# One engine instead of two makes the weights' remainders in the steps of the recurrence's scan

## The chip, the cores and the metric

The kernel runs on one core of one Trainium2 chip. The metric is the device time of the whole program in microseconds (us). Five engines of the core matter here, each with its own queue of instructions that runs in order: TensorE (PE in the profile) multiplies matrices, VectorE (DVE) and GpSimd (POOL) do elementwise work, ScalarE (ACT) does elementwise functions, and SyncE (SP) issues the transfers. They wait for each other by semaphores.

## The reference, cut to what matters

Two layers of an encoder over x of (1, 256, 2048) in float32. Each layer:

```python
xn   = rms_norm(x, pre_norm[layer])
proj = xn @ w_in[layer]                     # q, k, v, gates of three mixers, merge gates
ya = dilated_attention(...) * silu(a_gate)
ob, _ = banded_window_attention(...)        # yb = ob * silu(b_gate)
yc = hgrn2_bidirectional(c_q, c_ff, c_fb, c_i, c_gate, lb_all[layer], hgrn_norm[layer])
y = g0 * (ya @ w_branch_a) + g1 * (yb @ w_branch_b) + g2 * (yc @ w_branch_c)
x = x + rms_norm(y @ w_out[layer], post_norm[layer])
```

The third mixer is a gated linear recurrence in both directions, S_t = diag(f_t) S_(t-1) + k_t v_t^T and o_t = S_t^T q_t, for 8 heads. It needs the running sums of log f over time.

## The kernel before, in words

**The stream of weights.** All weights of both layers come as 368 tiles of 128 x 2048 float32 (1 MB each), one per step g, 184 steps a layer. Float32 accuracy comes from splitting: w = w_hi + w_lo and x = x_hi + x_lo, and PE adds three products, w_hi x_hi, w_hi x_lo and w_lo x_hi, of 8 matmuls each. ACT makes w_hi (a rounded copy, line 487), and then DVE and POOL make w_lo = raw - w_hi (line 490) side by side: DVE columns 0 to 1279 (`SPLIT = 1280`), POOL columns 1280 to 2047. In step s each of them works on the tile of step s + 2. PE does the two products with w_hi (`hi_pass`), then small products of the mixers, then the one with w_lo (`lo_pass`), for which it waits for both engines:

```python
pe.wait_ge(lo_dve, g)
pe.wait_ge(lo_pool, g)
```

w_hi has three buffers, so ACT makes the w_hi of step s + 2 only once PE has finished step s - 1.

**The recurrence** is cut into four units of two heads each, one after another. Unit u begins at step REC[u] (80, 95, 110 and 125 of each layer), and its levels l = 0 to 7 begin at step REC[u] + 7, one level a step. Within a level the work goes round four engines:

- ACT makes two decays with Exp (lines 860 and 862), once POOL has scanned the level before and DVE has used the decays before.
- POOL, in levels 0 to 6, scans: three operations on running sums (lines 622, 623, 625), once the decays of the level are there. The code puts its w_lo of the step ahead of them.
- DVE, after its w_lo of the step, takes over the product of an earlier level from PE (COPY_PREDICATED, line 1095) and multiplies q by the decay (line 1100).
- PE makes the level's products ("side" in the profile), two levels at once in every second step, between hi_pass and lo_pass.

In step REC[u] + 15 PE makes the last of them, DVE takes it over (line 1103), and behind lo_pass PE makes the unit's output, for which it waits for that copy. Transposes (line 958) and the gating of other branches (lines 1190, 1199, 1209, 1256) run on DVE in the same steps, as written out by the code.

Lines of the steps in question: `lo(g)` of POOL at 585, of DVE at 890, the loop of POOL with the scan at 602 to 625, `lo_pass` at 1312.

Of the kernel before, what the change touches and what calls it, by code (L numbers as in the profile page):

```python
# [36 lines left out]
TILE = QK * CW  # L37
# [20 lines left out]
LEVELS = 8  # L58
# [20 lines left out]
NSTEPS = len(STEPS)  # L79
# [26 lines left out]
REC = [TURN_B[1] + 2 + 15 * u for u in range(4)]  # L106
FIRST_LEVEL = 7
# [15 lines left out]
TOTAL = DEPTH * NSTEPS  # L123
# [15 lines left out]
def build(nc, W, X, X_TURNED, CONST, MASKS, LMASKS, PAR, POST, OUT):  # L139
# [4 lines left out]
    with ExitStack() as ctx:  # L144
# [3 lines left out]
        def sem(name):  # L148
            return ctx.enter_context(nc.semaphore(name))
# [142 lines left out]
        hi_ready, lo_dve, lo_pool = sem("hi_ready"), sem("lo_dve"), sem("lo_pool")  # L292
# [17 lines left out]
        for u in range(4):  # L310
            g, j = u // 2, 2 * (u % 2)
# [9 lines left out]
        def split_at(s):  # L321

            return TURN_AT.get(s - 2)
# [165 lines left out]
        def w_lo_of(eng, g, cols):  # L489
            return eng.tensor_tensor(w_lo[:, g % LANDING, cols], raw[:, g % LANDING, cols], w_hi[:, g % ROUNDED, cols].bitcast(F32),  # L490
                                     ALU.subtract)

        DVE_COLS, POOL_COLS = slice(0, SPLIT), slice(SPLIT, TILE)

        def evacuated(eng, S, c):

            if c in TURNED:
                eng.wait_ge(S.staged, TURNED.index(c) + 1)
            else:
                eng.wait_ge((S.acc_free0, S.acc_free1)[c % 2], len([x for x in range(c % 2, c + 1, 2) if x not in TURNED]))  # L500

        with nc.Block() as block:
# [75 lines left out]
            def _(pool):  # L578
                count = [0]

                def link(ins):
                    count[0] += 1
                    ins.then_inc(pool_chain, 1)
                    pool.wait_ge(pool_chain, count[0])

                def lo(g):

                    pool.wait_ge(hi_ready, g)
                    w_lo_of(pool, g, POOL_COLS).then_inc(lo_pool, 1)

                def power(dst, src, mean):

                    n = src.shape[1]
                    link(pool.tensor_scalar(dst, src, mean, EPS, ALU.mult, ALU.add))
                    return pool.tensor_tensor(dst, dst, half_neg[:, :].broadcast_to([P, n]), ALU.pow)
# [3 lines left out]
                for layer in range(DEPTH):  # L599
                    S = of_layer[layer]  # L600
                    for s in range(NSTEPS):
                        if layer == 0 and s == 0:
                            lo(1)
                        g = layer * NSTEPS + s + 2
                        if s < NSTEPS - 1 and g < TOTAL:
                            lo(g)
                        if s == 3:

                            pool.wait_ge(S.x_squared, 2)
                            link(power(x_rstd, x_sumsq, 1.0 / D))  # L610
                            pool.tensor_scalar(half_rstd, x_rstd, 0.5, None, ALU.mult).then_inc(S.x_rstd_ready, 1)
                        for u in range(4):
                            l = s - REC[u] - FIRST_LEVEL
                            if 0 <= l < LEVELS - 1:

                                pool.wait_ge(S.decays, LEVELS * u + l + 1)
                                pb_lo, _ = halves(PI[:, 0], l)
                                _, pf_up = halves(PI[:, 1], l)
                                rf_lo, _ = halves(RX[:, 0], l)
                                _, rb_up = halves(RX[:, 1], l)  # L620
                                n, L = 512 >> (l + 1), 1 << l
                                pool.tensor_tensor(rf_lo, rf_lo, pf_up[:, :, L - 1:L].broadcast_to([P, n, L]), ALU.subtract)  # L622
                                link(pool.tensor_tensor(rb_up, rb_up, pb_lo[:, :, 0:1].broadcast_to([P, n, L]), ALU.subtract))  # L623
                                grown = crossed(PI, 0, 512 + L, l)
                                pool.tensor_tensor(grown, grown, crossed(PI, L, 511, l, step=0), ALU.add).then_inc(S.scanned, 1)  # L625
                            if s == REC[u] + FIRST_LEVEL + 9:

                                pool.wait_ge(S.rec_squared, u + 1)
                                link(power(rec_rstd, rec_sq, 1.0 / HD))
                                by_tile = lambda v: v.rearrange("p (h m) -> p h m", m=MT)  # L630
                                pool.tensor_tensor(by_tile(rec_rstd), by_tile(rec_rstd),
                                                   x_rstd[:, None, :].broadcast_to([P, 2, MT]),
                                                   ALU.mult).then_inc(S.rec_rstd_ready, 1)
                        c = ENDS.get(s - 1)
                        if c is not None and CHUNKS[c][0] == "z_c":
                            j = CHUNKS[c][1]
                            pool.wait_ge(S.gated, 8 + j + 1)
                            part = y[:, :, j * CW:(j + 1) * CW]
                            pool.tensor_tensor(part, part, stage[:, :, :], ALU.add).then_inc(S.summed, 1)
                    for m in range(MT):  # L640

                        pool.wait_ge(S.out_summed, m + 1)
                        pool.tensor_tensor(rstd[:, m:m + 1], sumsq[:, m:m + 1], half_neg[:, :], ALU.pow).then_inc(S.out_rstd, 1)
                        if m == 0 and layer + 1 < DEPTH:
                            lo((layer + 1) * NSTEPS + 1)
# [236 lines left out]
            def _(dve):  # L882
# [7 lines left out]
                def lo(g):  # L890

                    dve.wait_ge(hi_ready, g)
                    w_lo_of(dve, g, DVE_COLS).then_inc(lo_dve, 1)

                def out_scaled(layer, i, m):

# [99 lines left out]
                for layer in range(DEPTH):  # L996
                    S = of_layer[layer]
                    g = layer * NSTEPS
# [40 lines left out]
                    for s in range(3, NSTEPS):  # L1039
# [133 lines left out]
                        n = split_at(s)  # L1173
# [60 lines left out]
                        for k in range(2):  # L1234
                            n = TURN_AT.get(s - k)
# [39 lines left out]
            def _(pe):  # L1275
# [36 lines left out]
                def lo_pass(s, halves_):  # L1312

                    g = layer * NSTEPS + s
                    c, q = STEPS[s]
                    if g:
                        pe.wait_ge(lo_dve, g)
                        pe.wait_ge(lo_pool, g)
                    for t in range(QK):
                        if g == 0:  # L1320
                            pe.wait_ge(w0_lo, t + 1)
                        w = w_lo[:, s % LANDING, t * CW:(t + 1) * CW]
                        for m in halves_:
                            ins = mm(acc[acc_of(layer, c)][:, m * CW:(m + 1) * CW], lhs(c, QK * q + t)[0][:, m * P:(m + 1) * P], w,
                                     start=False, stop=(q == CHUNKS[c][2] // QK - 1 and t == QK - 1))
                    return ins
# [234 lines left out]
```

## Time and profile before

| | |
|---|---|
| time, median of 3 runs | 2150.15 us (2149.91 to 2150.84) |
| the profiled execution | 2148.14 us, of which span 2146.3 us |
| granted TensorE clock | 0.999 of full speed |
| PE busy | 2130.7 us of the span, 99% |
| DVE busy | 1563.1 us, 73% |
| POOL busy | 1246.6 us, 58% |
| ACT busy | 1062.1 us, 49% |
| w_lo on POOL, 367 times | 1016.6 us, 2.77 us each |
| w_lo on DVE, 371 times | 613.6 us, 1.66 us each |

The span runs from the first to the last instruction; the 1.8 us between it and the time lie around it. A busy PE streams matmuls back to back, and PE's starts, not its busy share, tell how far apart two steps are. Shares are means over the whole program; the steps of the recurrence are 7 levels with a scan for 4 units in 2 layers, 56 of 368.

### The profile page before, as it was taken

What the parts mean: (1) busy time and instruction counts of PE and PEld (TensorE: products, weight loads), DVE (VectorE), ACT (ScalarE), POOL (GpSimd) and SP (SyncE); (2) the same over time, 40 slices, a digit from 0 to 9 for tenths busy, and PEclk for the clock granted to TensorE, in tenths of its full rate; (3) what the DMA queues carried; (4) which work ended last, traced back from release to release, by engine and by line L of the source; (5) the groups of instructions that cost most, each with busy time, mean ns of one, the idle gap of its engine ahead of it and who ended that gap; (6) DMA issues with size and microseconds to landing.
All of it is one profiled execution on the core that took longest, in us unless ns stands there. A gap on an engine that the chain in (4) does not pass through costs nothing.

```text
span 2146.3 us, 28836 instructions
## 1 busy us (share of the span) xinstructions
PE 2130.7 (99%) x11590; PEld 1765.3 (82%) x11590; DVE 1563.1 (73%) x2184; ACT 1062.1 (49%) x1040; POOL 1246.6 (58%) x583
## 2 busy tenths in 40 slices
PE   9999999999999999999999999999999999999998
PEld 8888888888888887888888888888888888878887
DVE  7982789898876786555388737898898767865653
ACT  6444344446566654434454434345566565544442
POOL 5455544436785867666544555443366857676664
PEclk9999999999999999999999999999999999999999
DMA  8555445455455454755565554453554454546554
GB/s 338 191 190 191 175 170 183 149 185 179 175 184 184 163 186 168 255 196 189 187 224 190 192 195 177 159 195 137 189 184 177 177 177 177 179 174 254 190 191 149
DMA packets 60404, 403.86 MB, mean 188 GB/s; under 512 B 7408, under 2 KB 7536, under 8 KB 12912
## 3 DMA queue, kind: packets, MB, share of 16 engines
q1 hardware_dynamic: 60128, 401.50, 52.1%
q8 instruction: 93, 1.52, 0.3%
q10 hardware_dynamic: 144, 0.52, 0.1%
q14 instruction: 39, 0.32, 0.0%
HBM read 397.80 MB, written 4.19 MB: 187 GB/s over the span
## 4 chain that ended last, share of the span: by engine, by line
PE 78%; DVE 11%; POOL 5%; issue 3%; ACT 3%; DMA 0%; DVEq 0%; POOLq 0%; ACTq 0%
PE acc L1277 74%; PE side L1277 4%; DVE w_lo L490 3%; POOL w_lo L490 2%; DVE arena L958 2%; POOL arena L625 1%; DVE arena L1100 1%; POOL arena L622 1%; DVE wide L958 1%; ACT w_hi L487 1%; POOL arena L623 1%; DVE arena L1095 1%; DVE arena L1069 0%; DVE arena L1060 0%; DVE arena L1062 0%
## 5 line engine op out<-in xcount | busy, mean ns | idle before, releaser
L490 POOL TENSOR_TENSOR w_lo<-raw,w_hi 128x768 fp32r<-128x768 f32 x367 | 1016.6, 2771 | 855.1 <-ACT w_hi L487 844.1
L487 ACT ACTIVATE w_hi<-raw 128x2048 fp32r<-128x2048 f32 x366 | 700.6, 1915 | 853.2 <-PE acc L1277 842.7
L490 DVE TENSOR_TENSOR w_lo<-raw,w_hi 128x1280 fp32r<-128x1280 f32 (+1 forms) x371 | 613.6, 1655 | 502.1 <-ACT w_hi L487 499.0
L1277 PE MATMUL acc<-w_hi,xT_hi 128*128 128x512 f32 x2112 | 653.9, 392 | 0.3 <-DVE w_hi L1003 0.2
L1277 PE MATMUL acc<-w_hi,xT_lo 128*128 128x512 f32 x2112 | 647.8, 389 | 0.0
L1277 PE MATMUL acc<-w_lo,xT_hi 128*128 128x512 f32 x2112 | 526.3, 391 | 0.0
L1277 PEld LDWEIGHTS acc<-w_hi,xT_lo 128*128 128x128 f32 x2112 | 396.4, 188 | 83.7 <-DVE xT_lo L451 0.2
L1277 PEld LDWEIGHTS acc<-w_lo,xT_hi 128*128 128x128 f32 x2112 | 393.9, 188 | 82.2 <-issue 0.3
L1277 PEld LDWEIGHTS acc<-w_hi,xT_hi 128*128 128x128 f32 x2112 | 392.8, 188 | 79.9 <-DVE w_hi L1003 0.4
L958 DVE STREAM_TRANSPOSE arena<-stage 32x256 f32<-32x256 f32 (+1 forms) x480 | 204.9, 427 | 7.1
L1100 DVE TENSOR_TENSOR arena<-arena 128x512 f32<-128x512 f32 x64 | 84.8, 1325 | 30.6 <-ACT arena L862 30.6
L958 DVE STREAM_TRANSPOSE arena<-arena 32x256 f32<-32x256 f32 x224 | 97.7, 436 | 3.4
L671 ACT ACTIVATE stage<-acc,small 128x512 f32<-128x512 f32 (+1 forms) x108 | 66.7, 668 | 43.5 <-DVE arena L958 43.5
L625 POOL TENSOR_TENSOR arena<-arena 128x512 f32<-128x512 f32 x56 | 82.9, 1480 | 4.4
L1277 PE MATMUL acc<-w_hi,yT_lo 128*128 128x512 f32 x256 | 81.4, 389 | 0.0
L1277 PE MATMUL acc<-w_hi,yT_hi 128*128 128x512 f32 x256 | 81.4, 389 | 0.0
L967 DVE STREAM_TRANSPOSE wide<-wide 32x128 f32<-32x128 f32 x256 | 77.5, 303 | 4.3 <-DVE small L1147 0.2
L1277 PE MATMUL acc<-w_hi,xP_hi 128*128 128x512 f32 x256 | 79.0, 390 | 0.0
L1277 PE MATMUL acc<-w_hi,xP_lo 128*128 128x512 f32 x256 | 78.9, 389 | 0.0
L1277 PEld LDWEIGHTS side<-arena 128*32 128x32 f32 (+1 forms) x1824 | 60.4, 123 | 21.9 <-issue 7.4
L622 POOL TENSOR_TENSOR arena<-arena 128x256 f32<-128x256 f32 x56 | 66.8, 1192 | 17.3 <-ACT arena L862 17.3
L1277 PE MATMUL side<-arena 128*32 128x32 f32 (+3 forms) x1824 | 70.2, 220 | 6.7 <-DVE arena L1103 4.7
(143 smaller groups left out, 1942.9 us busy)
## 6 DMA issues: line engine op xcount, KB each, us to landing
raw<-w_stream SPq DMA_DIRECT2D x366, 1024.0 KB, 4.8
x_out<-arena SPq DMA_DIRECT2D x16, 256.0 KB, 2.9
arena<-x_turned_in SPq DMA_DIRECT2D x4, 514.0 KB, 7.5
arena<-x_in SPq DMA_DIRECT2D x2, 1024.0 KB, 14.8
arena<-x_in SPq DMA_DIRECT2D x4, 512.0 KB, 5.6
wide<-post_in SPq DMA_DIRECT2D x2, 1024.0 KB, 7.5
arena<-x_out SPq DMA_DIRECT2D x4, 512.0 KB, 5.6
raw<-w_stream SPq DMA_DIRECT2D x3, 512.0 KB, 7.2
```

Of the source, the lines that this page charges most:

```text
L487: return act.activation(w_hi[:, g % ROUNDED, :], raw[:, g % LANDING, :], ACT.Copy)
L490: return eng.tensor_tensor(w_lo[:, g % LANDING, cols], raw[:, g % LANDING, cols], w_hi[:, g % ROUNDED, cols].bitcast(F32), ALU.subtract)
L622: pool.tensor_tensor(rf_lo, rf_lo, pf_up[:, :, L - 1:L].broadcast_to([P, n, L]), ALU.subtract)
L623: link(pool.tensor_tensor(rb_up, rb_up, pb_lo[:, :, 0:1].broadcast_to([P, n, L]), ALU.subtract))
L625: pool.tensor_tensor(grown, grown, crossed(PI, L, 511, l, step=0), ALU.add).then_inc(S.scanned, 1)
L671: ins = act.activation(dst[:, m], src[:, m], func, scale=scale[:, m:m + 1])
L958: ins = dve.transpose(dst[ch].rearrange("p h (m t) -> p m h t", m=MT)[:, :, :, pos], src[pos].rearrange("p m (h d) -> p m h d", d=HD)[:, : ...
L967: ins = dve.transpose(by_tile(probsT_a[b][keys_])[:, :, queries], by_tile(scores_a[b][queries])[:, :, keys_])
L1095: ins = dve.copy_predicated(S_diag, lmasks[:, l - 2:l - 1, :].broadcast_to([P, 4, P]), src)
L1100: dve.tensor_tensor(decayed_q(l), q, EQ[:, 0], ALU.mult).then_inc(S.mixed, 1)
L1277: return pe.matmul(out, a, b, start=start, stop=stop)
```

## The change

`whole(g)` says whether step g - 2 is one in which POOL scans (levels 0 to 6 of a unit). For such a tile POOL makes nothing and DVE makes all 2048 columns. PE's wait for POOL counts the tiles that POOL has made by then instead of all. Lines behind the new functions are 9 higher in the kernel after.

```diff
+        def whole(g):
+            at = g % NSTEPS - 2
+            return any(0 <= at - r - FIRST_LEVEL < LEVELS - 1 for r in REC)
+
+        def shared_until(g):
+            return len([n for n in range(1, g + 1) if not whole(n)])
...
                         g = layer * NSTEPS + s + 2
-                        if s < NSTEPS - 1 and g < TOTAL:
+                        if s < NSTEPS - 1 and g < TOTAL and not whole(g):
                             lo(g)
...
                     dve.wait_ge(hi_ready, g)
-                    w_lo_of(dve, g, DVE_COLS).then_inc(lo_dve, 1)
+                    w_lo_of(dve, g, slice(0, TILE) if whole(g) else DVE_COLS).then_inc(lo_dve, 1)
...
                         pe.wait_ge(lo_dve, g)
-                        pe.wait_ge(lo_pool, g)
+                        pe.wait_ge(lo_pool, shared_until(g))
```

The first place is POOL's queue where unit 0 of the first layer begins its levels (the run of w_lo ahead of them, then levels 0 and 1). Before:

```order
L490 TENSOR_TENSOR w_lo<-raw,w_hi 128x768 x84
L622 TENSOR_TENSOR arena<-arena 128x256
L623 TENSOR_TENSOR arena<-arena 128x256
L625 TENSOR_TENSOR arena<-arena 128x2x256
L490 TENSOR_TENSOR w_lo<-raw,w_hi 128x768
L622 TENSOR_TENSOR arena<-arena 128x128x2
```

And in the kernel after, where lines 622, 623 and 625 are 631, 632 and 634:

```order
L490 TENSOR_TENSOR w_lo<-raw,w_hi 128x768 x83
L631 TENSOR_TENSOR arena<-arena 128x256
L632 TENSOR_TENSOR arena<-arena 128x256
L634 TENSOR_TENSOR arena<-arena 128x2x256
L631 TENSOR_TENSOR arena<-arena 128x128x2
L632 TENSOR_TENSOR arena<-arena 128x128x2
```

The w_lo ahead of each scan is gone, so that a level's scan follows the one before it directly.

The second place is DVE's queue at the end of unit 3 (the last level with a scan, level 7, and the step in which the last product is taken over). Before:

```order
L490 TENSOR_TENSOR w_lo<-raw,w_hi 128x1280
L1095 COPY_PREDICATED arena<-lmasks,side 128x512
L1100 TENSOR_TENSOR arena<-arena 128x512
L1199 SCALAR_TENSOR_TENSOR stage<-stage,acc 128x1024
L490 TENSOR_TENSOR w_lo<-raw,w_hi 128x1280
L1095 COPY_PREDICATED arena<-lmasks,side 128x512
L1100 TENSOR_TENSOR arena<-arena 128x512
L1209 TENSOR_TENSOR arena<-arena,stage 128x2x512
L490 TENSOR_TENSOR w_lo<-raw,w_hi 128x1280
L1095 COPY_PREDICATED arena<-lmasks,side 128x512
L1103 COPY arena<-side 128x512
```

And after, with the lines 9 higher (1104, 1109, 1208, 1218, 1112):

```order
L490 TENSOR_TENSOR w_lo<-raw,w_hi 128x2048
L1104 COPY_PREDICATED arena<-lmasks,side 128x512
L1109 TENSOR_TENSOR arena<-arena 128x512
L1208 SCALAR_TENSOR_TENSOR stage<-stage,acc 128x1024
L490 TENSOR_TENSOR w_lo<-raw,w_hi 128x1280
L1104 COPY_PREDICATED arena<-lmasks,side 128x512
L1109 TENSOR_TENSOR arena<-arena 128x512
L1218 TENSOR_TENSOR arena<-arena,stage 128x2x512
L490 TENSOR_TENSOR w_lo<-raw,w_hi 128x1280
L1104 COPY_PREDICATED arena<-lmasks,side 128x512
L1112 COPY arena<-side 128x512
```

Nothing changes its place on DVE; the w_lo in the steps of levels 0 to 6 is wider, and those of level 7 and of the last step are not.

## Rows read from the trace of the kernel before

**Rows 1.** Page, busy time of each engine over the span.

```profile
PE 2130.7 (99%) x11590; PEld 1765.3 (82%) x11590; DVE 1563.1 (73%) x2184; ACT 1062.1 (49%) x1040; POOL 1246.6 (58%) x583
```

**Rows 2.** Waits of PE over the span: us in total, times, longest.

```profile
PE side L1277 <- DVE arena L1103: 4.7, 4, 1.9
PE side L1277 <- DVE arena L1100: 2.2, 6, 0.7
```

**Rows 3.** Timeline of PE, ends of units 0 to 3: start, duration, [idle before].

```profile
565.67 2.05 PE L1277 MATMUL side<-arena 128*128 128x128 f32 x16 [0.46 <-DVE arena L1103]
...
652.17 2.07 PE L1277 MATMUL acc<-w_lo,xT_hi 128*128 128x512 f32 x8
...
655.78 0.71 PE L1277 MATMUL acc<-w_hi,xT_hi 128*128 128x512 f32 x2
...
740.89 2.07 PE L1277 MATMUL acc<-w_lo,bT_hi 128*128 128x512 f32 x8
...
744.84 0.48 PE L1277 MATMUL acc<-w_hi,xT_hi 128*128 128x512 f32 x1
...
830.64 2.07 PE L1277 MATMUL acc<-w_lo,xT_hi 128*128 128x512 f32 x8
...
836.39 0.71 PE L1277 MATMUL acc<-w_hi,xT_hi 128*128 128x512 f32 x2
```

**Rows 4.** Timeline of PE, products of levels for which it waited.

```profile
733.92 0.65 PE L1277 MATMUL side<-arena 128*32 128x64 f32 x32 [0.33 <-DVE arena L1100]
...
799.73 0.46 PE L1277 MATMUL side<-arena 128*32 128x32 f32 x32 [0.70 <-DVE arena L1100]
...
811.87 0.46 PE L1277 MATMUL side<-arena,wide 128*32 128x32 f32 x32 [0.18 <-DVE arena L1100]
```

**Rows 5.** Timeline of DVE, one level of unit 0, first layer.

```profile
539.32 1.92 DVE L490 TENSOR_TENSOR w_lo<-raw,w_hi 128x1280 fp32r<-128x1280 f32 x1
541.15 0.75 DVE L1095 COPY_PREDICATED arena<-lmasks,side 128x512 f32<-128x512 uint8 x1
541.79 1.71 DVE L1100 TENSOR_TENSOR arena<-arena 128x512 f32<-128x512 f32 x1
543.53 1.79 DVE L958 STREAM_TRANSPOSE arena<-stage 32x256 f32<-32x256 f32 x4
545.36 1.79 DVE L490 TENSOR_TENSOR w_lo<-raw,w_hi 128x1280 fp32r<-128x1280 f32 x1
```

**Rows 6.** Timeline of POOL, the same level.

```profile
539.84 3.11 POOL L490 TENSOR_TENSOR w_lo<-raw,w_hi 128x768 fp32r<-128x768 f32 x1
542.91 1.10 POOL L622 TENSOR_TENSOR arena<-arena 128x256 f32<-128x256 f32 x1
543.97 0.64 POOL L623 TENSOR_TENSOR arena<-arena 128x256 f32<-128x256 f32 x1
544.69 1.11 POOL L625 TENSOR_TENSOR arena<-arena 128x512 f32<-128x512 f32 x1
```

**Rows 7.** Views of the tile w_lo and of line 1100: duration in ns, min/median/max.

```profile
L490 DVE TENSOR_TENSOR w_lo<-raw,w_hi x371: 681/1493/3180, 7.5 to 2124.8; 128x1280 fp32r<-128x1280 f32 x184, 128x512 fp32r<-128x512 f32 x2
L490 POOL TENSOR_TENSOR w_lo<-raw,w_hi x367: 1832/3142/3168, 11.7 to 2124.8; 128x768 fp32r<-128x768 f32 x184
...
L1100 DVE TENSOR_TENSOR arena<-arena x64: 669/1284/1732, 516.6 to 1895.9; 128x512 f32<-128x512 f32 x64
```

**Rows 8.** Timelines of ACT and DVE, last two steps of unit 3.

```profile
821.10 0.63 ACT L860 ACTIVATE arena<-arena 128x512 f32<-128x512 f32 x1 [2.79 <-POOL arena L625]
...
822.16 1.90 ACT L487 ACTIVATE w_hi<-raw 128x2048 fp32r<-128x2048 f32 x1
...
829.07 2.85 DVE L1209 TENSOR_TENSOR arena<-arena,stage 128x1024 f32<-128x1024 f32 x1
...
833.86 0.67 DVE L1103 COPY arena<-side 128x512 f32<-128x512 f32 x1
```

**Rows 9.** Timeline of PE, start of the step of level 7 of unit 3.

```profile
819.64 0.62 PE L1277 MATMUL acc<-w_hi,xT_hi 128*128 128x512 f32 x2
```

## The prediction

> **What bounds the kernel now.** I began with the busy times: PE works for 2130.7 of 2146.3 us, and no other engine is above 73% (PEld is PE's own loading of weights) [rows 1]. So only what makes PE stand still, or what makes it do more, can move the time; its matmuls are the same in both kernels. The next view is whom PE waits for [rows 2]. The reader should see what is missing there: no row names w_lo. PE never stands at the third product for either of the two engines whose split is changed. What it waits for is two copies and products of DVE in the recurrence, line 1103 (4 times, 4.7 us) and line 1100 (6 times, 2.2 us). Both are in the steps that the change touches, since DVE and POOL work there on the recurrence and on w_lo in turn.
>
> How long PE really stands is read from its starts. At the end of a unit, from the start of the third product to the start of the next step, unit 1 takes 655.78 - 652.17 = 3.61 us, and PE waits for nothing there. Unit 2 takes 744.84 - 740.89 = 3.95, and unit 3 takes 836.39 - 830.64 = 5.75, so 0.34 and 2.14 us are lost; in unit 0 the row itself gives 0.46 [rows 3]. Three products of levels waited 0.33, 0.70 and 0.18 [rows 4]. That is 4.15 us a layer. The second layer has the same code, and the counts say that it repeats it: line 1103's four waits, 4.7 us, are twice 0.46 and the longest, 1.9. So 8.3 us in both layers. The idle times of single rows leave out a little, since a matmul is put down as busy while it drains: for unit 3 the row of the waits says 1.9 where the starts say 2.14 [rows 2, 3]. With as much for each of the other four, the ceiling is 8.3 + 2 x 4 x 0.2 = 9.9 us. Nothing more is to be had: what the change can give lies between 0 and 9.9 us.
>
> **What is removed.** POOL loses 56 w_lo (7 levels, 4 units, 2 layers). Alone one takes 1.83 us, beside DVE's up to 3.17 [rows 7]. POOL is not waited for at w_lo, so the 56 x 1.83 = 102 us are worth nothing by themselves. They are worth something where the scan is late. In the last steps of unit 3 they are: ACT stood 2.79 us for POOL's line 625 before the Exp at 821.10, and only behind this Exp and its pair could it begin w_hi at 822.16 [rows 8]. PE had begun that step at 819.64 [rows 9], and w_hi needs nothing more than the step before to be over. So w_hi is 822.16 - 819.64 = 2.5 us late, DVE's w_lo behind it too, and the queue of DVE ends in line 1103, done at 833.86 + 0.67 = 834.53. The third product began at 830.64 and lasts 2.07, to 832.71. Take 1.83 us from each level in POOL's queue and it catches up within two levels; w_hi is then bound by PE. Line 1103 comes 2.3 to 2.5 us sooner, at 832.0 to 832.2, before PE is through. The 2.14 us go, 4.3 in both layers; what is last there then is PE's own third product. On the way, DVE's line 1209 is stretched to 2.85 us by a w_lo of POOL of level 7, which stays [rows 8]; if it falls on it again, it eats some of the 0.5 us to spare, not more.
>
> **What is added.** DVE makes 768 more columns in each of the 56 steps. From 512 to 1280 columns a w_lo grows from 681 to 1493 ns, 1.057 ns a column [rows 7], so 2048 columns take 1.49 + 0.81 = 2.30 us. The bounds: 0.81 is the least by that slope, and by proportion to its whole time 1.49 x 0.6 = 0.90 is the most. I take 0.81; in all it is 45 us more of DVE, or 50 us. PE's third product hides it as long as DVE's queue keeps up. What is queued behind the wider w_lo is the take-over (line 1095), the product with the decay (line 1100), for which PE waits, and the transposes. In unit 0 nothing covers it: DVE goes from one instruction to the next without idle time, a turn of 545.36 - 539.32 = 6.04 us [rows 5]. The products of levels in rows 4 stand (811.87 - 799.73 - 0.18) / 2 = 5.98 us a level apart, so DVE in unit 0 just keeps pace, already late.
>
> **What is given back to DVE.** In that turn three operations are longer than alone. w_lo has 1.92 for 1.49, and line 1100 has 1.71 for 0.67 [rows 5, 7]. POOL's w_lo has 3.11 for 1.83 [rows 6, 7]. They take turns: POOL's w_lo ends at 542.95, and line 1100, begun at 541.79, needs 0.55 more from then; line 622 ends 0.51 behind line 1100. Laid end to end the operations with two inputs are 1.49 + 0.67 + 1.83 + 0.51 + 0.64 + 1.11 = 6.25 us a level, which is the whole turn [rows 5 to 7]. With the change they are 2.30 + 0.67 + 0.51 + 0.64 + 1.11 = 5.23. In the new turn DVE has 2.30, then 0.64 to the start of line 1100, 0.67 for it, and 1.82 for the transposes to the next w_lo: 5.43 us if it never meets the scan. If line 1100 and w_lo each meet an operation of the scan, they wait on average half of one and at most all of it; for one meeting with line 623 and a little of line 625 I add 0.5, so 5.9. The turn is then 0.1 to 0.6 us shorter than 6.04 and not 0.81 longer. Over six turns DVE comes 0.6 to 3.6 us sooner at line 1103 of unit 0, where 0.46 is wanted. The same exchange holds in unit 2 (0.33 and 0.34).
>
> The Trainium skill (SBUF — State Buffer, "Who interferes with whom") says why this is an exchange: a DVE instruction with two inputs in SBUF and a GpSimd instruction that reads SBUF hold a shared pair of ports for their whole length, and the other one blocks. The trace agrees, with 3.11 for 1.83 and 1.71 for 0.67 [rows 5 to 7]. Without that rule nothing would come back to DVE, and the wider w_lo would be a plain 0.81 a turn; with it the turn falls by as much as POOL's hold. It speaks against the change in one thing, that 2.30 us are one hold.
>
> **Where it may stay.** At 799.73 in unit 3 the wait of 0.70 comes at level 2, before POOL's queue has had many w_lo to fall behind with, and DVE has the gating of another branch in its queue there, which the change leaves. I expect this wait to stay about as it is, 0.8 us a layer, and 0.3 us a layer left over in units 0 and 2. The sum: 9.9 - 2 x 1.1 = 7.7 us by the ceiling, 8.3 - 2.2 = 6.1 by the rows alone. I take 7.5, nearer to the starts, since these are what the time is made of. For the profiled execution 2148.14 - 7.5 = 2140.6; the median before stands 2.0 us above it, so I forecast 2150.15 - 7.5 = 2142.6 us. The span of this forecast alone is a gain of 4.5 to 10, so 2140 to 2145.6.
>
> **Rivals.**
>
> *Only the end of unit 3 moves, or nothing.* DVE's lateness in units 0 and 2 stays, because the scan now meets its wider w_lo, and line 1103 of unit 3 gains in part. For it: DVE has no slack in unit 0. Against: the 2.5 us by which w_hi is late are not DVE's. Gain 0 to 4.3 us, the middle 2.1: 2148.0. That the split never mattered, since PE never waits for w_lo, is the end of this case: 2150.15.
>
> *DVE becomes the bound, slower.* One mechanism: in a packed stretch each wider w_lo pushes the rest of DVE's queue back by 0.81, because POOL's scan, no longer held back by its own w_lo, falls on DVE's instructions instead and takes the 1.04 back from line 1100. Its place is unit 0, six turns, and unit 2, three, in front of line 1103. Price: 9 x 0.81 = 7.3 us a layer, 14.6 in both, since line 1103 is already late in both units; less the 4.3 of unit 3: 10.3 us slower, 2160.5. It decides from the point at which less than 0.81 of the 0.43 + 1.04 = 1.47 us of meeting in a turn goes away; if half of the 0.81 comes back, 7.3 are lost and 4.3 won (2153.2), and it is no loss at all from some 70% on. Against it: in rows 5 line 1100 is long only by POOL's w_lo, and that is what goes. The Trainium skill gives the mechanism (the same page, "SBUF: two separate sides": whichever starts first keeps the pair for the whole instruction). If POOL always came first, each of line 1100 and w_lo would wait for up to 1.11 [rows 6], 2.2 in a turn, and this rival would be right.
>
> **How the numbers follow.** A measurement of this kernel can tell about 0.2%, 4.3 us, from no change. Forecast 0.63, first rival 0.24, slower rival 0.13. The forecast lies almost all beyond 4.3 us of gain; with a little of the first rival, faster 0.66. The first rival, less that, and the milder cases of the second, give same 0.22. Slower 0.12. The low end of the range is the ceiling and 0.7 for the runs' own spread, 2150.15 - 10.6 = 2139.5. The high end takes in the first rival to its end and leaves most of the slower one outside: 2150.5.
>
> **What the profile after would show.** Right: POOL has 56 fewer w_lo; a wider w_lo has a median near 2.3 us; line 1100 (then 1109) has a mean near 0.9 to 1.1 us, not 1.3; ACT's idle time for POOL's scan at the end of unit 3 is gone, and PE has no wait of 1.9 for line 1103 (then 1112); PE's busy time is the same and its span shorter by 7 us. Wrong in the sum: waits for line 1112 or 1109 in unit 0 above 0.5 us. The forecast falls if PE waits longer for DVE in total than the 6.9 us of now, or if w_lo turns up among what PE waits for.

## The result, and the profile after

The changed kernel takes 2153.85 us (median of 17 runs, 2152.13 to 2155.45). In the same sessions the kernel before took 2149.87 us (17 runs, 2147.84 to 2150.87). The ratio is 1.0021, with a 95% interval of 1.0014 to 1.0028: 4.0 us slower, where 7.5 us of gain was forecast. The profiled execution took 2154.63 us, with a span of 2152.8 us; that is 6.5 us over the profiled one of before.

First the page's busy times, which answer to [rows 1].

```profile
PE 2131.5 (99%) x11590; PEld 1767.1 (82%) x11590; DVE 1554.1 (72%) x2184; ACT 1062.9 (49%) x1040; POOL 1138.7 (53%) x527
```

POOL has 56 instructions and 108 us less. DVE, which was given 768 more columns 56 times, is busy for 9 us less, so what it gets back is more than what it takes on. By these shares the change worked. The waits of PE (us in total, times, longest) say that it did not; they answer to [rows 2].

```profile
PE side L1286 <- DVE arena L1109: 6.6, 8, 1.5
PE side L1286 <- DVE arena L1112: 4.7, 4, 2.2
PE acc L1286 <- DVE w_hi L1012: 1.5, 1, 1.5
```

Line 1109 (1100 before) makes PE wait for 6.6 us where it was 2.2. Line 1112 (1103 before) still makes it wait for 4.7, but its longest wait has grown from 1.9 to 2.2. The third row lies at the start of the weights' stream, ahead of every changed step, where the kernel before waited for 0.2. It is part of why the two profiles stand 2.5 us further apart than the medians.

Where does the time go? PE's timeline gives the places, first layer (start, duration, tile, idle before). These rows answer to [rows 3, 4].

```profile
564.09 2.07 PE L1286 MATMUL acc<-w_lo,xT_hi 128*128 128x512 f32 x8
566.37 2.05 PE L1286 MATMUL side<-arena 128*128 128x128 f32 x16 [0.21 <-DVE arena L1112]
...
735.55 0.66 PE L1286 MATMUL side<-arena 128*32 128x64 f32 x32 [1.49 <-DVE arena L1109]
...
742.52 2.07 PE L1286 MATMUL acc<-w_lo,bT_hi 128*128 128x512 f32 x8
...
826.43 0.66 PE L1286 MATMUL side<-arena 128*32 128x64 f32 x32 [0.75 <-DVE arena L1109]
...
833.41 2.07 PE L1286 MATMUL acc<-w_lo,xT_hi 128*128 128x512 f32 x8
837.64 3.56 PE L1286 MATMUL side<-arena 128*128 128x128 f32 x16 [2.16 <-DVE arena L1112]
840.96 0.71 PE L1286 MATMUL acc<-w_hi,xT_hi 128*128 128x512 f32 x2
```

Subtract the rows of before and a ledger stands. At the third product of unit 0's end the changed kernel is 564.09 - 563.14 = 0.95 us late (before's row is in the next fence), with no wait of a changed step behind it in either kernel: this part dates from the start of the stream. At the third product of unit 2's end it is 742.52 - 740.89 = 1.63 late, at that of unit 3 it is 833.41 - 830.64 = 2.77, and at the start of the next step 840.96 - 836.39 = 4.57. The rows of before that [rows 3] lacks, both layers:

```profile
563.14 2.07 PE L1277 MATMUL acc<-w_lo,xT_hi 128*128 128x512 f32 x8
...
834.58 2.05 PE L1277 MATMUL side<-arena 128*128 128x128 f32 x16 [1.87 <-DVE arena L1103]
...
1899.13 2.07 PE L1277 MATMUL acc<-w_lo,xT_hi 128*128 128x512 f32 x8
...
1904.88 0.71 PE L1277 MATMUL acc<-w_hi,xT_hi 128*128 128x512 f32 x2
```

And the second layer's end of unit 3 in the changed kernel:

```profile
1905.35 2.07 PE L1286 MATMUL acc<-w_lo,xT_hi 128*128 128x512 f32 x8
1909.58 2.05 PE L1286 MATMUL side<-arena 128*128 128x128 f32 x16 [2.15 <-DVE arena L1112]
1911.38 0.71 PE L1286 MATMUL acc<-w_hi,xT_hi 128*128 128x512 f32 x2
```

There the lag is 1905.35 - 1899.13 = 6.22, then 1911.38 - 1904.88 = 6.50, the whole difference of the spans. So unit 0 gains a little (a wait of 0.21 where 0.46 was). Unit 2 loses over 1 us a layer at its last level (1.49 where 0.33 was). Unit 3, whose end was to give 2.14 us a layer, loses over its levels 1.1 us in the first layer, most of it in the wait of 0.75 at 826.43, where PE did not wait before, and at its end 1.8 in the first layer and 0.3 in the second.

### Unit 3: a ring that runs through DVE's w_lo

This is DVE, POOL and ACT in two levels of unit 3 after the change. ACT's rows answer to [rows 8]; brackets in a row hold the idle time before it and what ended it.

```profile
814.79 2.29 DVE L490 TENSOR_TENSOR w_lo<-raw,w_hi 128x2048 fp32r<-128x2048 f32 x1 [1.11 <-ACT w_hi L487]
...
819.34 0.69 DVE L1109 TENSOR_TENSOR arena<-arena 128x512 f32<-128x512 f32 x1 [1.60 <-ACT arena L871]
821.15 2.29 DVE L490 TENSOR_TENSOR w_lo<-raw,w_hi 128x2048 fp32r<-128x2048 f32 x1 [1.11 <-ACT w_hi L487]
```

```profile
814.87 3.19 POOL L634 TENSOR_TENSOR arena<-arena 128x512 f32<-128x512 f32 x1
819.38 1.15 POOL L631 TENSOR_TENSOR arena<-arena 128x256 f32<-128x256 f32 x1 [1.32 <-ACT arena L871]
...
821.20 3.19 POOL L634 TENSOR_TENSOR arena<-arena 128x512 f32<-128x512 f32 x1
```

```profile
818.15 0.64 ACT L869 ACTIVATE arena<-arena 128x512 f32<-128x512 f32 x1 [3.39 <-POOL arena L634]
818.70 0.61 ACT L871 ACTIVATE arena<-arena 128x512 f32<-128x512 f32 x1
819.21 1.90 ACT L487 ACTIVATE w_hi<-raw 128x2048 fp32r<-128x2048 f32 x1
824.50 0.64 ACT L869 ACTIVATE arena<-arena 128x512 f32<-128x512 f32 x1 [3.39 <-POOL arena L634]
```

Follow one turn from POOL's end at 814.87 + 3.19 = 818.06. ACT makes the decay pair (818.15, 818.70) and then w_hi at 819.21, done at 821.1. DVE begins w_lo at 821.15. The first two of POOL's three scan instructions have meanwhile run, and the third, line 634, comes at 821.20, 0.05 us behind DVE. It takes 3.19 us where it takes 1.06 alone: DVE's 2.29 and its own work, end to end. Then ACT has its decays, at 824.50. The turn is 824.50 - 818.15 = 6.35 us, while PE wants 5.98 us a level, as the prediction read from [rows 4]. So each level falls 0.37 us further behind PE, over three turns the 1.1 us of the ledger. POOL, DVE and ACT are all idle in every turn; none of them is the bound, the ring is.

The Trainium skill (SBUF — State Buffer, "SBUF: two separate sides") says of the ports that VectorE and GpSimd share that, between a VectorE instruction with two inputs in SBUF and a GpSimd one that reads SBUF, whichever starts first keeps the pair of ports for its whole length. The trace agrees: 0.05 us of lead cost POOL 2.1 us.

Now the same ring before the change, POOL's part:

```profile
813.00 2.25 POOL L625 TENSOR_TENSOR arena<-arena 128x512 f32<-128x512 f32 x1
...
818.77 2.21 POOL L625 TENSOR_TENSOR arena<-arena 128x512 f32<-128x512 f32 x1
820.94 1.84 POOL L490 TENSOR_TENSOR w_lo<-raw,w_hi 128x768 fp32r<-128x768 f32 x1
```

Line 625 was held there too, for less, by DVE's shorter w_lo:

```profile
818.34 1.70 DVE L490 TENSOR_TENSOR w_lo<-raw,w_hi 128x1280 fp32r<-128x1280 f32 x1 [0.73 <-ACT w_hi L487]
```

The turn was 818.77 - 813.00 = 5.77 us, just inside PE's 5.98. With DVE's w_lo at 2.29 for 1.70 it should be 0.59 longer, 6.36, and it is 6.35. And POOL's own w_lo, the 1.84 us that the change takes away, lay at 820.94 beside ACT's decay pair and w_hi (821.10 to 824.06, [rows 8]). All but a little of it was covered. What was not covered is small: it kept line 622 back until 817.02, so that line 623 ran into the start of DVE's w_lo, which took 1.70 us for 1.49. The run in which POOL is relieved and nothing is added (the next one) has a turn of 5.54 us, 0.23 less than here. So the change took off 0.23 us a turn and put on 0.80, with 768 columns for the one DVE instruction that the ring passes through.

### The profile page after: what moved, and what is told of

It reads as the page before. It is cut to its first block, busy times and chain, and to the rows that moved or that the text cites. A ratio compares the mean times of both kernels' runs of the same rounds, so it can differ in the third digit from the quotient of the medians.

```text
span 2152.8 us, 28780 instructions
## 1 busy us (share of the span) xinstructions
PE 2131.5 (99%) x11590; PEld 1767.1 (82%) x11590; DVE 1554.1 (72%) x2184; ACT 1062.9 (49%) x1040; POOL 1138.7 (53%) x527
## 4 chain that ended last, share of the span: by engine, by line
PE 79%; DVE 10%; issue 3%; ACT 3%; POOL 3%; DMA 0%; DVEq 0%; POOLq 0%; ACTq 0%
PE acc L1286 75%; PE side L1286 4%; DVE w_lo L490 3%; DVE arena L967 2%; POOL arena L634 1%; DVE arena L1109 1%; ACT w_hi L487 1%; DVE wide L967 1%; DVE arena L1104 1%; POOL arena L631 1%; POOL arena L632 1%; ACT arena L871 0%; DVE arena L1078 0%; DVE arena L1069 0%; DVE arena L1071 0%
## 5 line engine op out<-in xcount | busy, mean ns | idle before, releaser
L490 POOL TENSOR_TENSOR w_lo<-raw,w_hi 128x768 fp32r<-128x768 f32 x311 | 887.2, 2853 | 848.0 <-ACT w_hi L487 836.0
L490 DVE TENSOR_TENSOR w_lo<-raw,w_hi 128x1280 fp32r<-128x1280 f32 (+2 forms) x371 | 632.7, 1707 | 531.7 <-ACT w_hi L487 528.8
L631 POOL TENSOR_TENSOR arena<-arena 128x256 f32<-128x256 f32 x56 | 73.3, 1308 | 137.5 <-ACT arena L871 137.5
L1109 DVE TENSOR_TENSOR arena<-arena 128x512 f32<-128x512 f32 x64 | 62.4, 975 | 17.6 <-ACT arena L871 17.6
```

Source lines behind the costliest of these rows:

```text
L1109: dve.tensor_tensor(decayed_q(l), q, EQ[:, 0], ALU.mult).then_inc(S.mixed, 1)
```

## The experiments

All times are medians, each ratio is to the kernel before, run beside it on the same chip (its median was 2148.53 to 2150.03 us there), with its 95% interval. "Last step" of a unit, in the expectations, is PE's time from one step's start to the next's.

### The relief alone

Only POOL's relief was kept: DVE makes its 1280 columns as before, and nobody makes the other 768 in the 56 steps. PE's third product reads w_hi there from column 1024 on, so this part of the computation is left out.

```diff
-                    w_lo_of(dve, g, slice(0, TILE) if whole(g) else DVE_COLS)...
+                    w_lo_of(dve, g, DVE_COLS)...
+                        if g and whole(g) and t >= 2:
+                            w = w_hi[:, g % ROUNDED, t * CW:(t + 1) * CW]
```

> Relief of POOL without more work for DVE: in the 56 steps DVE makes its 1280 columns and nobody makes the other 768; PE takes w_hi instead of w_lo for the columns from 1024 on there (left out of the computation: that part of w_lo). Theory H/S: with a hold of 1.49 instead of 2.29 us the level of unit 3 is 1.9 + 1.4 + 1.1 + 1.2 = 5.6 us at most, below what PE needs, so the ends of unit 3 cost nothing; unit 0 has no wait left; unit 2 keeps a wait of at most 1 us a layer, since POOL's shared w_lo of level 7 still comes early. Span 2141 to 2144, which is what the relief alone was meant to bring, 5 to 7 us less than before and 9 to 11 less than the changed kernel. Against: if the loss comes from something else that moved with POOL, the span stays above 2147.

2138.93 us, ratio 0.9949 (0.9934 to 0.9964): 11.1 us faster than before (9.4 between the two profiled executions), and PE waits for nothing in the recurrence any more. The wait of up to 1 us that the expectation left to unit 2 did not come. POOL's rows show the ring:

```profile
812.34 1.14 POOL L631 TENSOR_TENSOR arena<-arena 128x256 f32<-128x256 f32 x1 [1.32 <-ACT arena L871]
...
814.15 2.38 POOL L634 TENSOR_TENSOR arena<-arena 128x512 f32<-128x512 f32 x1
817.88 1.13 POOL L631 TENSOR_TENSOR arena<-arena 128x256 f32<-128x256 f32 x1 [1.35 <-ACT arena L871]
```

The turn is 817.88 - 812.34 = 5.54 us, with DVE's w_lo at 1.49 in it. Add the 0.80 us by which the wider one is longer (2.29) and it is 6.34, which is the changed kernel's 6.35. With the relief alone ACT still stands 2.58 us for line 634 before its Exp at 816.65, and only the w_hi of 823.90, in the step of level 7, waits for PE (1.93 us). So the relief shortens the ring by little and does not take ACT's wait away; a turn is then 0.44 us below PE's 5.98, and that is enough. The ceiling of the prediction was about right (9.9, and 11.1 measured), and the 768 columns cost the changed kernel 2153.85 - 2138.93 = 14.9 us, though only 45 us of work spread over 56 steps were added to an engine 73% busy.

### Taking the scan off DVE's 2.3 us instruction

The columns stay with DVE, but in the levels in which POOL scans, w_lo waits until the scan of the level before is over. It then starts behind line 634 and beside ACT's decay pair, in place of just ahead of line 634.

```diff
                     dve.wait_ge(hi_ready, g)
+                    for u in range(4):
+                        l = g % NSTEPS - 2 - REC[u] - FIRST_LEVEL
+                        if 0 < l < LEVELS - 1:
+                            dve.wait_ge(S.scanned, (LEVELS - 1) * u + l)
```

> As the changed kernel, but in the 56 steps DVE's w_lo of level l also waits until POOL has scanned level l-1. Theory H: in unit 3 the scan is never blocked by w_lo; a level there takes what PE needs (5.9) instead of 6.36, the wait of 2.5 us before the unit's output goes nearly away (below 0.5), TensorE's clock no longer falls there, and the span is 5 to 8 us shorter than the changed kernel's (2152.8), near 2145 to 2148. In unit 0 the wait costs DVE something, at most 1 us a layer. Theory L: DVE only gets later, the span is 2 or more us longer than the changed kernel's.

2145.41 us, ratio 0.9983 (0.9973 to 0.9992). ACT's decay rows of unit 3:

```profile
808.21 0.64 ACT L869 ACTIVATE wide<-arena 128x512 f32<-128x512 f32 x1 [1.02 <-POOL arena L634]
...
809.27 1.91 ACT L487 ACTIVATE w_hi<-raw 128x2048 fp32r<-128x2048 f32 x1
813.24 0.63 ACT L869 ACTIVATE arena<-arena 128x512 f32<-128x512 f32 x1 [2.06 <-POOL arena L634]
...
815.49 1.92 ACT L487 ACTIVATE w_hi<-raw 128x2048 fp32r<-128x2048 f32 x1 [1.10 <-PE acc L1290]
```

The turn falls from 6.35 to 813.24 - 808.21 = 5.03 us, and from the last row on it is PE that w_hi waits for, as the prediction had wanted. No wait at the end of unit 3 is left, in either layer. Adding a wait took the ratio from 1.0021 to 0.9983, some 8 us, and only the order of the two engines was changed. What stays in PE's waits is the level of unit 2, with 1.5 us in each layer, and an early level of unit 3, with 0.8 and 0.6, which stood there before too (0.70 in [rows 4]):

```profile
PE side L1290 <- DVE arena L1113: 4.4, 4, 1.5
```

(In kernels with this wait, line 1109 stands at 1113 and line 1112 at 1116.)

The next run has the wait in unit 3 alone: `for u in (3,)`.

> The changed kernel with the wait for the scan in unit 3 alone. Theory: all that the wait gained over the changed kernel lies in unit 3, so the last step of unit 3 takes 8.1 us, the one of unit 0 8.5, level 6 of unit 2 8.2, and the whole is within 1 us of the kernel that has the wait in all units (ratio to the kernel before 0.998). Rival (the wait in units 0 to 2 matters as well): the ratio stays at 0.9995 or above, with stalls in units 0 to 2 longer than in the changed kernel.

2145.17 us, ratio 0.998 (0.9971 to 0.9989), PE's waits 4.5 and 0.4 us. The same as with the wait everywhere: all of its worth is in unit 3, which settles that the meeting there is the main cause.

And the wait without the change, in the kernel before, with the split kept:

> The kernel before, with one wait added and nothing widened: in the levels in which POOL scans, DVE's remainders (128 x 1280, still shared with POOL) wait for the end of the scan of the level before. Theory (POOL's relief is needed; the wait only keeps DVE's 2.3 us instruction off the scan): without relief POOL still works 7.1 us a level in unit 0 and the wait takes nothing off it, so ratio to the kernel before 1.000 to 1.003, the last step of unit 3 stays at 10.0 us or more, and that of unit 0 at 8.7 us or more. Rival (the scan's being met by any remainder of DVE is the whole cost, the relief is worth nothing): the last step of unit 3 falls to 8.1 us and the kernel gains 4 us or more.

2151.59 us, ratio 1.0009 (1.0 to 1.0018). The wait is worth nothing without POOL's relief. The end of unit 3 improves in part (PE waits 1.33 us there and not 1.87), and earlier places lose it again (1.44 for 0.70 and 0.71 for 0.18 at the two levels of [rows 4], 0.78 for 0.46 at unit 0's end). POOL's rows show the ring's other path:

```profile
815.22 1.85 POOL L490 TENSOR_TENSOR w_lo<-raw,w_hi 128x768 fp32r<-128x768 f32 x1
817.02 1.89 POOL L622 TENSOR_TENSOR arena<-arena 128x256 f32<-128x256 f32 x1
...
819.59 1.41 POOL L625 TENSOR_TENSOR arena<-arena 128x512 f32<-128x512 f32 x1
820.96 1.85 POOL L490 TENSOR_TENSOR w_lo<-raw,w_hi 128x768 fp32r<-128x768 f32 x1
```

POOL goes without a pause, 820.96 - 815.22 = 5.74 us a turn, with its w_lo inside it. Two paths lie nearly level here, one through DVE's w_lo (5.77 in the kernel before) and one through POOL's own. To cut one alone leaves the other: the wait here cut DVE's, and the change cut POOL's and stretched DVE's.

### Splitting the hold

If 2.29 us in one hold is the harm, two instructions of 1280 and 768 columns on DVE should help.

```diff
-                    w_lo_of(dve, g, slice(0, TILE) if whole(g) else DVE_COLS)...
+                    if whole(g):
+                        w_lo_of(dve, g, DVE_COLS)
+                        w_lo_of(dve, g, POOL_COLS).then_inc(lo_dve, 1)
```

> In the 56 steps DVE makes w_lo in two instructions, 1280 and then 768 columns, POOL nothing. Theory H (one long hold): in unit 3 POOL's last scan operation (line 634) comes about 0.1 us behind DVE's w_lo and is blocked for its 2.2 us, which makes a level there 6.36 us long; with a gap after 1280 columns it gets in after 1.4, so a level falls to about 5.6 to 5.8, the waits of PE at the end of unit 3 fall from 2.5 to about 2 or less, the span falls by 2 to 4 us against the changed kernel's. Theory L (only DVE's load): two instructions are 0.1 us more work a step, the span is the same or up to 2 us longer, and the levels of unit 3 stay at 6.3 or more.

2157.65 us, ratio 1.0042 (1.0025 to 1.0059; 4 runs), slower than the change itself. The end of unit 3 was indeed free of waits. But PE now waits earlier in that unit, 2.48 us in the first layer and 2.30 in the second where the changed kernel had 0.86 and 0.69, so what the split did for the ring itself can't be told from this run:

```profile
806.92 0.46 PE L1290 MATMUL side<-arena 128*32 128x32 f32 x32 [2.48 <-DVE arena L1113]
```

In unit 2 another instruction gets in between the two pieces. DVE and then POOL:

```profile
731.47 4.20 DVE L490 TENSOR_TENSOR w_lo<-raw,w_hi 128x1280 fp32r<-128x1280 f32 x2
```

```profile
732.02 2.83 POOL L490 TENSOR_TENSOR w_lo<-raw,w_hi 128x768 fp32r<-128x768 f32 x1 [0.19 <-ACT w_hi L487]
```

POOL's w_lo of level 7, still shared, takes the pair between the pieces; the two need 4.20 us and PE waits for 2.98 at line 1113. PE's waits for DVE in the recurrence sum to 11.7 us here and to 11.3 in the changed kernel, so the waits themselves are not what makes this run slower. The clock behind them is: over the 4.6 us behind the wait of 2.98 the granted clock was 0.50 and the third product took 3.78 us for 2.11, and over the 3.6 us behind the wait of 2.48 it was 0.63. Waits were traded for fewer and longer ones, and those cost more than their length.

### Unit 2: the shared w_lo that came early

In the changed kernel POOL has nothing before its w_lo of level 7 but the scan. It begins 1.1 us sooner than before, and now it is ahead of line 1109 (DVE, then POOL):

```profile
733.81 1.68 DVE L1109 TENSOR_TENSOR arena<-arena 128x512 f32<-128x512 f32 x1
```

```profile
732.14 2.81 POOL L490 TENSOR_TENSOR w_lo<-raw,w_hi 128x768 fp32r<-128x768 f32 x1 [1.03 <-ACT w_hi L487]
```

POOL holds the pair until 734.95, and line 1109 takes 1.68 us for 0.67. Before, it was line 1100 at 732.96 for 0.91, with POOL's w_lo begun at 733.28. Three kernels attack this level. The first gives level 7 to DVE too:

```diff
-            return any(0 <= at - r - FIRST_LEVEL < LEVELS - 1 for r in REC)
+            return any(0 <= at - r - FIRST_LEVEL < LEVELS for r in REC)
```

> whole() covers level 7 too, so POOL's w_lo of level 7 is gone as well (64 steps instead of 56). Theory S (the shared w_lo of level 7 now comes earlier, since POOL is free, and falls on DVE's line 1109): the wait of PE in unit 2 (1.5 us, at 735) falls below 0.4, in unit 3 line 1109 of level 7 takes 0.7 and not 1.7 us, the last wait falls by about 1 us; the span is 4 to 6 us shorter than the changed kernel's. Theory L: 8 more steps of 0.81 us in front of a late copy make it 1 to 3 us longer.

2154.7 us, ratio 1.0029 (1.0018 to 1.004). The wait is gone at this level and comes back one step on, at unit 2's end: 2.04 us for line 1112 at 745.16, in a place where no wait of PE stood. DVE had no idle time from 730 to 744, and the 0.8 us more of the wider w_lo stay in its queue. The larger part is once more a meeting: POOL, now idle before it, began its next w_lo at 740.38, and DVE's line 1199 (two gating instructions begun at 739.97) took 2.52 us for the 0.88 of the changed kernel.

The second has the wait of the section above and holds POOL's w_lo of level 7 back until DVE's product of level 6 is done:

```diff
+                        for u in range(4):
+                            if s == REC[u] + FIRST_LEVEL + LEVELS - 1:
+                                pool.wait_ge(S.mixed, (LEVELS + 1) * u + LEVELS)
```

> As e2_after_scan, and in the step of level 7 POOL's shared w_lo waits until DVE has made the product of level 6. Theory S: line 1109 of level 6 in unit 2 is not held up by it (0.7 us instead of 1.7), the step at 730 takes 7.1 to 7.2 instead of 8.2 us in both layers, the span is 2.0 us shorter than that of e2_after_scan (2143.6), 2141.5. Against: DVE is late there by its own wider w_lo, and the step stays at 8.2; or POOL's w_lo falls on the next operation with two inputs and the unit's end gets 0.5 to 1 us longer.

2143.49 us, ratio 0.9971 (0.9959 to 0.9983). The third has the wait, and unit 2 shared as before:

> As e2_after_scan, but unit 2 shares its w_lo as before. The end of unit 2 is then that of the kernel before (7.04 instead of 8.20 at level 6), units 0 and 3 as in e2_after_scan: the span is 2.3 us shorter than that of e2_after_scan, 2141.3, and 5.2 shorter than before. If units hand their lateness on, unit 3 changes with it.

2143.75 us, ratio 0.9971 (0.996 to 0.9982). In the one the wait of 1.5 falls to 0.46 us, in the other to 0.55 and 0.58; PE's waits for the recurrence are 2.3 and 0.4 us in the one, 2.6 and 0.4 in the other. Both lie 1.4 to 1.7 us below the version with the wait in unit 3 alone, and got there in two ways. The first keeps DVE's wide w_lo in unit 2 and only moves POOL's, which then starts at 734.47, behind line 1109 (0.68 us). So this second cause is shown too: the order in which the two engines come for the pair at this one level.

### Which unit holds what

The changed kernel, with unit 3 shared as before (`for r in REC[:3]`):

> The change in units 0 to 2 alone; unit 3 shares its w_lo as before. If the loss is mostly in unit 3 (3 us by the starts, and 1.5 us by the clock), the span is about 4.5 us shorter than the changed kernel's, and 1.8 us longer than before, since unit 2 costs 1.2 us a layer more and unit 0 gives 0.3 back. If unit 3's loss was only handed on from unit 2, its steps stay as in the changed kernel.

2151.42 us, ratio 1.0011 (1.0001 to 1.002). Without unit 3 the loss is about halved (2.4 us less by the medians, where 4.5 were expected), and what PE's waits in the recurrence add to those of before is unit 2's, 1.43 us in each layer for 0.33 and 0.31. With the wait, unit 3 alone (`REC[3:]`), and units 0 and 3:

> DVE makes the remainders alone only in unit 3, behind the wait for the scan; units 0 to 2 are shared as in the kernel before (the wait stands there too). Theory: of the gain of the version without unit 2 (2143.8 us, 0.9971) unit 0 holds some 0.3 us a layer, so ratio 0.997 to 0.998, last step of unit 3 8.1 us, level 6 of unit 2 7.0 to 7.3, last step of unit 0 8.8 us. Rival (unit 0 held more): 0.999 or above with unit 0's last step beyond 9 us.

> The same with units 0 and 3 alone. Theory: unit 1 never made TensorE wait, in either kernel (its last step took 8.06 us in both), so its relief is worth nothing: ratio 0.997 +- 0.001, equal to the version with units 0, 1 and 3, and 0.3 to 0.6 us below the version with unit 3 alone. Rival: without relief unit 1 now ends late, by over 0.3 us a layer, and the ratio is 0.998 or more.

2145.49 us, ratio 0.9982 (0.9973 to 0.9991), and 2143.83 us, ratio 0.9973 (0.9962 to 0.9984). The second equals the version with units 0, 1 and 3: unit 1's relief is worth nothing. Unit 0 holds 1.7 us, more than the expectation gave it. Without relief the wait harms unit 0, as PE's row of its end in the first of the two says:

```profile
566.39 2.05 PE L1290 MATMUL side<-arena 128*128 128x128 f32 x16 [0.79 <-DVE arena L1116]
```

0.79 us, where the kernel before had 0.46 [rows 3] and the relieved ones 0.2. So the estimate for unit 0 missed a cost of the wait itself.

### POOL scans first

POOL keeps its 768 columns, in the kernel before, but makes them behind the scan of the step.

```diff
-                        if s < NSTEPS - 1 and g < TOTAL:
+                        late = any(0 <= s - r - FIRST_LEVEL < LEVELS - 1 for r in REC)
+                        if s < NSTEPS - 1 and g < TOTAL and not late:
                             lo(g)
...
                                 pool.tensor_tensor(grown, ...).then_inc(S.scanned, 1)
+                                lo(g)
```

> The kernel before, its split of the columns kept, but in the 56 steps POOL scans first and makes its w_lo behind the scan. If only POOL's order was in the way, the end of unit 3 is healed as with the relief (2 us a layer) and the span is 3 to 5 us shorter than before (2143 to 2146). If the shared ports are full (6.25 us of holds a level), the order alone changes little, since POOL's w_lo then falls between two scans anyway and holds line 1100: the span is within 2 us of before, or longer.

2160.46 us (4 runs, 2158.26 to 2163.98), ratio 1.0046 (1.0029 to 1.0063). In unit 3 POOL's queue repeats as before, scan and w_lo in turn, and the ring is 826.10 - 820.35 = 5.75 us by ACT's rows: there the order inside POOL's queue changes nothing (5.77 before). The loss is at the ends of the units, where PE waits for line 1105 (1103 before):

```profile
567.65 2.05 PE L1279 MATMUL side<-arena 128*128 128x128 f32 x16 [1.69 <-DVE arena L1105]
...
746.47 0.71 PE L1279 MATMUL side<-arena 128*128 128x128 f32 x4 [2.01 <-DVE arena L1105]
...
841.23 3.78 PE L1279 MATMUL side<-arena 128*128 128x128 f32 x16 [3.49 <-DVE arena L1105]
```

The w_lo put off come together there (three in one piece of 7.15 us from 557.88 in POOL's timeline), and DVE's own is stretched by them to 3.01 us.

## Why the prediction was wrong

**The step that failed** is "Take 1.83 us from each level in POOL's queue and it catches up within two levels; w_hi is then bound by PE". It read ACT's 2.79 us of idle time for POOL's line 625 as lateness of POOL's queue. It did not ask what line 625 itself had waited for. That was DVE's w_lo, which waits for w_hi, which waits in ACT's queue behind the decays that line 625 releases. Rows of before had it: line 625 took 2.21 us for 1.06, and POOL's w_lo lay beside ACT's work. The step treated POOL's relief and DVE's extra columns as two sums, and the second was put at nothing here, as hidden under PE's third product. In the ring they are one: 0.23 us a turn comes off where 1.83 was counted (5.77 to 5.54 with the relief alone), and 0.80 goes on, to 6.35 against PE's 5.98. The prediction's own signs said so: ACT's idle time for the scan grew from 2.79 to 3.39 us, and PE's waits for DVE from 6.9 to 11.3.

**The slower rival had the shared pair, but the other way round and in the wrong place.** It had POOL's scan hold up DVE, priced that at 0.81 us a turn in units 0 and 2, and credited unit 3 with 4.3 us of gain. In the runs DVE's w_lo holds up POOL's scan, and in unit 3: the wait there alone takes the ratio from 1.0021 to 0.998. That its milder figure, 2153.2, lies near the measured 2153.85 is luck. The prediction did name what counted, "that 2.30 us are one hold", and gave it no price.

**Unit 0** went as worked out. DVE's turn was forecast at 5.43 us to 5.9, or 0.1 to 0.6 us less than before:

```profile
540.35 2.29 DVE L490 TENSOR_TENSOR w_lo<-raw,w_hi 128x2048 fp32r<-128x2048 f32 x1
...
543.19 1.11 DVE L1109 TENSOR_TENSOR arena<-arena 128x512 f32<-128x512 f32 x1
...
546.16 2.29 DVE L490 TENSOR_TENSOR w_lo<-raw,w_hi 128x2048 fp32r<-128x2048 f32 x1
```

546.16 - 540.35 = 5.81 us, against 6.04 before [rows 5], the next turn was 5.34, and 0.25 us of the 0.46 went. The price of the columns (2.30 us forecast, 2.29 measured) and the mean of line 1109 (0.9 to 1.1 forecast, 0.975 measured) were right as well.

**Unit 2** was taken to share unit 0's exchange. But its last product stands against a w_lo of POOL that the change does not remove and that now starts 1.1 us sooner. The prediction looked at this level-7 w_lo in unit 3 only, where it had 0.5 us of room.

**The ceiling** was 9.9 us; with the relief alone 11.1 came. The residue of 1.1 us a layer was about right for the versions with the wait: the best one keeps 2.7 us in both layers together, and the early wait of unit 3, forecast to stay at 0.8 us, was 0.86 and 0.69 in the changed kernel. The relief alone removed that one too, so DVE's other work alone does not keep it.

**The size of the loss** has a third part. In the first layer PE waited 0.3 us longer at unit 3's end and lost 1.8 there. The windows show why (the stretch and its length, the busy times of PE, PEld, DVE, ACT and POOL, then the granted clock, the share of DMA, GB/s):

```profile
837.60:840.90 3.30, 3.26 (x15) 3.27 (x16) 1.41 (x1) 0.00 (x0) 3.09 (x1) 0.51 0.59 248
1909.50:1912.00 2.50, 2.42 (x19) 2.34 (x20) 1.46 (x2) 0.33 (x3) 2.49 (x1) 1.00 0.86 357
```

Behind the wait of 2.16 us the granted clock was 0.51, the level of 1.2 GHz, and the unit's sixteen products took 3.56 us for 2.05. In the second layer a wait of 2.15 left the clock at 1.00.

## What to carry to other kernels

Where one engine waits for another, ask what the other one's instruction was held by before counting its queue as the cause; in a stretch in which several engines are idle in every turn, write the ring out with its parts, and price a change by what it does to that sum alone. Two engines that share a resource are not a balance of loads: here the same columns on the same engine made the kernel 0.2% slower or 0.2% faster, by whether they started 0.05 us ahead of an instruction of the scan or behind it. And what is freed comes sooner somewhere else, so look at the first thing that the relieved engine still does.

## What the runs showed of the hardware

*The clock falls behind some waits and not behind others of the same length.* It fell behind 2.16 us in one layer and not behind 2.15 in the other; in the run with unit 3 as before it fell behind 1.87 (0.73 over the next 2.8 us), and in the kernel before it did not behind 1.87. In the split version it fell behind 2.98 (over the next 4.6 us 0.50 in the first layer and 0.67 in the second) and 2.48, and not behind 2.30. Behind 3.49 us, where POOL scans first, it was at 0.51 for 6 us. A fall cost 1.5 us in the one worked out above. The ten runs of the kernel with unit 3 as before lie in three groups, near 2149.8, 2151.5 and 2153.5 us, with mean clocks from 0.999 down to 0.997. Steps of 1.7 to 2.0 us fit one fall more or less each; only the profiled execution shows one, so for the others it is not shown. Versions without a wait over 1.5 us in their profile spread over 0.6 to 1.7 us in all, the changed kernel over 3.3, and the one with level 7 on DVE over 6.25. A wait of about 2 us on PE thus costs more than its length, some of the time.

*A lead of 0.05 us decides 2 us, and it repeats.* The order at the pair was the same at the three turns read in the first layer (DVE ahead by 0.13, 0.08 and 0.05 us). As long as the ring closes through the same pair, the two engines come to it at nearly the same distance. At the next turn DVE had another instruction ahead (line 1208), POOL came first by 0.14 us (827.52 against 827.66), and line 634 took 1.06 us.

**The best version** that was run is the one that holds POOL's w_lo of level 7 back, 2143.49 us, and the two without unit 2 are level with it (2143.75 and 2143.83). They are 0.3% faster than the kernel before, 6.5 us for the first. What stays open is how to give the 768 columns to DVE at no cost: the run without them is still 4.6 us below.
